# First layer: silu of a gate tile as exponential on ScalarE with sum, reciprocal and product on VectorE

### What is the reference?

```python
q, kc, vc, ks, vs, kw, vw, gate, z = jnp.split(u @ w_in, points, axis=-1)
...
o = gate[..., 0:1] * o_c + gate[..., 1:2] * o_s + gate[..., 2:3] * o_w
o = o.astype(u.dtype).reshape(b, s, NSA_WIDTH) * jax.nn.silu(z)
return o @ w_out
```

### What does the change do?

Silu on ScalarE is replaced by an exponential of -z from the bank into the tile's home in SBUF on ScalarE (`z_exponential`), and then, on VectorE, adding one, the reciprocal, and the product with the bank (`z_take`). The bank is given back after the product. On VectorE this stands at the end of the step at which ScalarE took the tile before, behind that step's score. The splits of z's weights for tiles 4 and later move from the third step of an eight to the fifth (ScalarE), and to the sixth and seventh (GpSimd). GpSimd's splits of the output weights begin three steps later. Two unused semaphores are dropped for the new one.

```diff
--- before.py
+++ after.py
@@ -197,7 +197,7 @@
 
         w_loaded = [sem(f"w_loaded{b}") for b in range(SLOTS + 1)]
         z_loaded, z_high, z_ready = [sem("z_loaded0"), sem("z_loaded1")], sem("z_high"), sem("z_ready")
-        z_done, z_taken = sem("z_done"), sem("z_taken")
+        z_done, z_exp, z_taken = sem("z_done"), sem("z_exp"), sem("z_taken")
         cmp1_low = sem("cmp1_low")
         w_high, w_ready = sem("w_high"), sem("w_ready")
         w_used = sem("w_used")
@@ -248,7 +248,7 @@
                 self.inv, self.p = sem(f"{name}_inv"), sem(f"{name}_p")
                 self.turned, self.high, self.low = sem(f"{name}_turned"), sem(f"{name}_high"), sem(f"{name}_low")
                 self.pv = sem(f"{name}_pv")
-                self.strip = [sem(f"{name}_strip0"), sem(f"{name}_strip1")]
+                self.strip = [sem(f"{name}_strip{p}") for p in range(0 if name == "mla" else 2)]
 
             def group(self, g):
                 return self.list[2 * self.branches * g][:2]
@@ -1450,12 +1450,26 @@
                 if t == KC - 1:
                     pool.sem_inc(w_ready, NSA_OUT - Z_UNIT)
 
-        def z_take(act, t):
+        def z_exponential(act, t):
 
             act.wait_ge(z_done, t + 1)
             if t >= 4:
                 act.wait_ge(nsa_flow.gated, 2 * (t - 3))
-            nc.scalar.activation(z_home(t), bank(Z_BANK), ACT.Silu).then_inc(z_taken, 1)
+            nc.scalar.activation(z_home(t), bank(Z_BANK), ACT.Exp, scale=-1.0).then_inc(z_exp, 1)
+
+        def z_take(dve, t):
+
+            z = z_home(t)
+            dve.wait_ge(z_exp, t + 1)
+            done("dve", nc.vector.tensor_scalar(z, z, 1.0, None, ALU.add))
+            settle("dve", dve)
+            done("dve", nc.vector.reciprocal(z, z))
+            settle("dve", dve)
+            nc.vector.tensor_tensor(z, bank(Z_BANK), z, ALU.mult).then_inc(z_taken, 1)
+
+        def z_half_step(t):
+
+            return KC * (t - 2) - 4 if t > 2 else 1
 
         def pair_tensor(pe, f):
 
@@ -1621,6 +1635,10 @@
                     inverse(i - 2)
                 if i < f.steps:
                     score(i)
+                if f is nsa_flow:
+                    for t in range(1, KC):
+                        if i == z_step(t) + 2:
+                            z_take(dve, t)
                 if f is mla_flow and i == 0:
                     rope_add(dve, 2)
                     rope_add(dve, 3)
@@ -1659,9 +1677,9 @@
                         compress_turned_high(act, 3)
                     for t in range(1, KC):
                         if i == z_step(t) + 2:
-                            z_take(act, t)
+                            z_exponential(act, t)
                     for t in range(2, KC):
-                        if i == (z_step(t - 2) + 3 if t > 2 else 1):
+                        if i == z_half_step(t):
                             z_high_part(act, t)
                     if 51 <= i < 59:
                         split_high(act, NSA_OUT + (i - 51) // 4, (i - 51) % 4, 4)
@@ -1745,10 +1763,10 @@
                     normalise(f.steps - 1)
                 if f is nsa_flow:
                     for t in range(3, KC):
-                        if i - z_step(t - 2) - 4 in (0, 1):
-                            z_low_part(pool, t, i - z_step(t - 2) - 4)
-                    if 53 <= i < 69:
-                        split_low(pool, NSA_OUT + (i - 53) // 8, (i - 53) % 8, 8)
+                        if i - z_half_step(t) - 1 in (0, 1):
+                            z_low_part(pool, t, i - z_half_step(t) - 1)
+                    if 56 <= i < 72:
+                        split_low(pool, NSA_OUT + (i - 56) // 8, (i - 56) % 8, 8)
                 if f is mla_flow and 16 <= i < 24:
                     split_low(pool, RUNS["mla_out"]["unit"], i - 16, 8)
                 if f is mla_flow and i == f.steps + LAG + 2:
@@ -2554,7 +2572,7 @@
             for j in range(NT):
                 act.wait_ge(bank_done, 4 * RUNS["nsa_k"]["block"] + j + 1)
                 nc.scalar.activation(split[:, KH + j * T:KH + (j + 1) * T], bank(j), ACT.Copy).then_inc(split_hi, 1)
-            z_take(act, 0)
+            z_exponential(act, 0)
             for g in range(3):
                 compress_turned_high(act, g)
             pair_scalar(act, nsa_flow)
@@ -2685,6 +2703,7 @@
             compress_softmax_vector(dve, 0)
             compress_softmax_vector(dve, 1)
             project_vector(dve, "nsa_k", low_keys)
+            z_take(dve, 0)
             for g in range(3):
                 compress_turned_low(dve, g)
             pair_vector(dve, nsa_flow)
```

### Where does the old version spend its time?

The page is one execution under the profiler, slowest core; times in us unless marked ns, Lnnn a source line. Parts: engine busy times, 40 slices in busy tenths (PEclk is TensorE's granted clock), DMA queues, the critical chain, the costliest instruction groups (busy, mean ns, idle before and its releaser), DMA issues.

```text
span 1405.3 us, 20958 instructions
## 1 busy us (share of the span) xinstructions
PE 1340.7 (95%) x7738; PEld 1095.5 (78%) x7738; DVE 658.6 (47%) x1617; ACT 748.3 (53%) x1576; POOL 760.5 (54%) x796
## 2 busy tenths in 40 slices
PE   6999989998999999999999999999999999999997
PEld 5878767776888787887788888778889887778885
DVE  4343456676351444554330011891463436887135
ACT  4253378878542465665442323893544355887252
POOL 4443256656744456665554425687555524586652
PEclk9999999999999999999999999999999999999999
DMA  6242001001424322221443223334316223002322
GB/s 234 90 151 90 30 31 61 31 29 64 149 91 150 132 79 76 90 76 61 150 180 120 90 98 111 130 112 165 105 62 229 108 89 72 2 16 102 139 90 60
DMA packets 28901, 138.66 MB, mean 99 GB/s; under 512 B 3584, under 2 KB 4096, under 8 KB 18048
## 3 DMA queue, kind: packets, MB, share of 16 engines
q1 hardware_dynamic: 15200, 98.05, 19.9%
q10 hardware_dynamic: 13600, 39.27, 8.0%
HBM read 127.86 MB, written 8.39 MB: 97 GB/s over the span
## 4 chain that ended last, share of the span: by engine, by line
PE 76%; DVE 7%; ACT 7%; POOL 4%; issue 2%; DMA 2%; SPq 0%; POOLq 0%; ACTq 0%; DVEq 0%
PE psum L524 47%; PE psum L558 9%; PE psum L1472 3%; PE psum L1429 3%; PE psum L1500 3%; PE psum L1520 3%; DVE w_free L1582 2%; PE psum L1078 2%; ACT w_free L964 2%; POOL w_lo L479 2%; PE psum L1052 2%; DMA w_raw<-in_weights 1%; PE psum L774 1%; PE psum L1485 1%; ACT x_r L1642 1%
## 5 line engine op out<-in xcount | busy, mean ns | idle before, releaser
L479 POOL TENSOR_TENSOR w_lo<-w_raw,w_hi 128x512 fp32r<-128x512 f32 (+2 forms) x163 | 389.8, 2405 | 279.8 <-ACT w_hi L468 270.1
L468 ACT ACTIVATE w_hi<-w_raw 128x2048 fp32r<-128x2048 f32 (+2 forms) x92 | 159.2, 1731 | 91.8 <-DMA w_raw<-in_weights 77.8
L524 PE MATMUL psum<-w_hi,split 128*128 128x512 f32 x608 | 195.1, 394 | 3.2 <-POOL w_lo L479 2.2
L524 PE MATMUL psum<-u_lo,w_hi 128*128 128x512 f32 (+1 forms) x428 | 169.2, 395 | 1.6 <-POOL w_lo L479 1.6
L524 PE MATMUL psum<-u_hi,w_lo 128*128 128x512 f32 (+1 forms) x428 | 166.8, 390 | 0.0
L524 PE MATMUL psum<-u_hi,w_hi 128*128 128x512 f32 (+1 forms) x428 | 166.8, 390 | 0.0
L964 ACT ACTIVATE w_free<-w_free,neg_max 128x512 f32<-128x512 f32 (+3 forms) x256 | 148.2, 584 | 10.0 <-DVE neg_max L1582 9.0
L524 PE MATMUL psum<-w_hi,u_lo 128*128 128x512 f32 (+2 forms) x352 | 134.2, 381 | 1.8 <-DVE u_lo L924 1.8
L524 PEld LDWEIGHTS psum<-w_hi,split 128*128 128x128 f32 x608 | 114.2, 188 | 27.5 <-POOL w_lo L479 3.0
L524 PE MATMUL psum<-w_hi,u_hi 128*128 128x512 f32 (+2 forms) x352 | 132.5, 377 | 0.0
L524 PE MATMUL psum<-w_lo,u_hi 128*128 128x512 f32 (+2 forms) x352 | 132.5, 376 | 0.0
(11 more groups left out here) (240 smaller groups left out, 2793.3 us busy)
## 6 DMA issues: line engine op xcount, KB each, us to landing
w_raw<-in_weights SPq DMA_DIRECT2D x83, 1024.0 KB, 4.8
x<-x_scratch ACTq DMA_DIRECT2D x12, 512.0 KB, 4.9
w_raw<-in_weights SPq DMA_DIRECT2D x10, 512.0 KB, 4.6
gain<-in_gains ACTq DMA_DIRECT2D x9, 512.0 KB, 5.2
gain<-in_strips ACTq DMA_DIRECT2D x16, 256.0 KB, 2.9
spare<-in_strips ACTq DMA_DIRECT2D x16, 256.0 KB, 2.8
x_scratch<-x ACTq DMA_DIRECT2D x8, 512.0 KB, 4.0
gain<-in_near ACTq DMA_DIRECT2D x8, 512.0 KB, 4.2
```

The lines of the kernel that those rows point to most:

```text
L468: high = nc.scalar.activation(w_hi[b][:, c], w_raw[b][:, c], ACT.Copy)
L479: low = nc.gpsimd.tensor_tensor(w_lo[b][:, c], w_raw[b][:, c], w_hi[b][:, c].bitcast(F32), ALU.subtract)
L524: mm = nc.tensor.matmul(dst, lhs, rhs, start=(a == 0 and k == 0 and (wl, ul) == (0, 1)), stop=(a + 1 == u and k + 1 == nk and (wl, ul) == ...
```

### How long did it take before?

| | |
|---|---|
| profiled execution | 1407.09 us, span 1405.3 us |
| PE busy | 1340.7 us (95%) |
| DVE busy | 658.6 us (47%) |
| ACT busy | 748.3 us (53%) |
| POOL busy | 760.5 us (54%) |
| window 254.70 to 279.50 us (one head pair, 8 steps) | PE 22.76, DVE 16.22, ACT 20.33, POOL 15.70 us busy |
| ACT_TABLE_LOAD at the silu (L1458) | 8, each 1283 ns |

### Did it help?

Slower: a run takes 2.4% more time than it did.

The changed kernel takes 1441.95 us (median, 1440.39 to 1442.6) against 1406.68 us: 1.0245 of the time before, 95% interval 1.0224 to 1.0266, so it is slower by about 35 us. Its profiled execution spans 1438.5 us.

What follows compares the result with a forecast made beforehand. The prediction took PE, waiting for z's one PSUM bank held by VectorE's three operations, as the bound: 16.5 us for tiles 2 to 6, about 7 and 2 for the others, +25, plus 8 for the clock, giving 1438 us, range 1422 to 1453.

Steps and rivals of the forecast that it cites:

- The duration of the reciprocal: VectorE, each z tile: about 6.5 ns a column by a straight line, so some 3.5 us on 512 columns.
- They begin only when the score of the step ends: VectorE's three operations start at 269.9, after the score; PE starts the next tile at about 275.0, 4.6 us later.
- Later waits of 1.2 us a round are absorbed: PE's waits behind the bank, 0.65 us and smaller ones, take up 1.2 us of the 4.6 us delay.
- 3.3 us for each of tiles 2 to 6 without the clock: PE's later start less absorbed waits: +3.3 us for each of five tiles, 16.5 us in all.
- 1.2 us each for the clock: Idle gaps of 5 us slow PE's clock in nearly every round, about 1.2 us each.
- the clock's whole term: PE's slower clock after idle gaps, over all rounds: 8 us in all.
- About 7 us for tiles 0 and 1, 2 us for tile 7: Tiles 0 and 1 add about 7 us; tile 7, after which PE waits only for VectorE's low part, about 2.
- The term for the opening: The loss at tiles 0 and 1, put at about 7 us.
- The removal of the table loads: ScalarE loses 2.6 us of loads a tile; PE could win back little more than its 2 us of idle time.
- The moved splits bring nothing or a microsecond: The moved splits fall where ScalarE and GpSimd wait, and bring nothing or a microsecond.
- The strongest case against: Reciprocal near 1 ns a column, three operations 2.2 us, time about 1404 us; within 0.5% had chance 0.06.

### Why was the prediction right?

The main cause of the slowdown, 35 us, is VectorE's reciprocal on 128x512, the middle one of the three operations (sum, reciprocal, product) that replace silu. It takes 3.35 us per tile while PE's only bank for z is held and while VectorE's next work for PE stands behind it. With the reciprocal alone left out the kernel took 1403.45 us, 38.5 us less than the changed kernel and about 4 us less than the kernel before.

- **The duration of the reciprocal, from 159 ns on 2 columns and 353 ns on 32, taken as 3.5 us on 512.** Right: 3.35 us. The three operations with their waits were put at 5.0 us and took 4.67 us (from 293.12 to 297.79).
- **They begin only when the score of the step ends, though the exponential is ready.** Right: in a round at about 295 us the exponential ended at 292.1 and the sum started at 293.12. PE's wait for the bank rose from 0.56 to 4.81 us.
- **Later waits of 1.2 us a round are absorbed.** Right: in a round of the changed kernel PE waits 0.19 us for VectorE's low part and 4.81 us for the bank, and the profile lists no other wait, where the waits of 0.65, 0.27 and 0.30 us behind the bank were before.
- **3.3 us for each of tiles 2 to 6 without the clock, and 1.2 us each for the clock.** The sum, 4.5 us, was measured as 4.6 us, but that is luck: each term was off by almost a microsecond, in opposite directions. With PE kept busy in the gaps of six tiles the kernel took 1430.47 us, 11.5 us less, where the clock's whole term had been put at 8 us, and a round fell from 29.4 to 27.3 us: the clock's part is 2.1 us. The row that the prediction drew on, eight transposes in 1.94 us where 1.09 is usual, gives 0.85 us; how 1.2 us came of it is not said. In the changed kernel more than one group is slowed: the six z matmuls behind the wait (2.90 us where they took 1.63 before) and, in three of five rounds, the twelve of the next scores (1.6 us where they take 0.95). What is left of a tile is 2.5 us instead of 3.3, though PE's listed waits in a round rose by 3.0 us (from 0.56 + 0.65 + 0.27 + 0.30 to 4.81). The moved splits work the other way: alone they shorten a round from 24.85 to 24.3 us, 0.30 us of it the last of these waits. What they do beside the reciprocal was not measured.
- **About 7 us for tiles 0 and 1, 2 us for tile 7.** 9.7 us and 1.4 us. The term for the opening was too small. Part of it is the clock again: after PE's wait of 4.04 us for tile 0's silu the twelve z matmuls took 4.58 us, where they had taken 3.00 us. With the reciprocal left out that wait was 0.66 us, and they took 3.00 us again. And PE's next wait for GpSimd, 1.25 us, stayed as long as it was, so nothing was absorbed there.
- **The removal of the table loads can win back little more than 2 us a round.** Right: with the exponential alone and nothing on VectorE the kernel took 1390.56 us, 16.6 us less than before over eight tiles, and PE was busy 24.73 of 25 us. A round fell from 24.85 to 22.3 us, 0.55 us of which the moved splits give alone.
- **The moved splits bring nothing or a microsecond.** Right for the time: by themselves they gave 1405.27 us, 0.9991 of the time before (0.9982 to 1.0001). In the trace they shortened each round by 0.55 us, which the total hardly shows.
- **The strongest case against, a reciprocal at about 1 ns a column and then no loss.** The premise was wrong: it is 6.25 ns a column. What was drawn from it is borne out in the nearest run: without the reciprocal, with 1.3 us of sum and product left where 2.2 us had been assumed for all three, the time is 1403.45 us, where 1404 us had been named.

The prediction treated the held bank as the whole of the wait. The runs show a second wait behind it: with the bank released right after the exponential the kernel still took 1420.73 us, since VectorE executes in order and the low part that PE's next transposes need stood behind z's three operations; PE waited 3.02 us there. So freeing the bank would recover 21 us, not 35. In the changed kernel this second wait is hidden behind the first (0.19 us), so leaving it out did not harm the forecast. But VectorE's three operations cost 30 us even with no bank held: 1420.73 us against 1390.56 us with the exponential alone.

The whole sum, each term a difference of two measured kernels: table loads gone and splits moved -16.6 us; sum, product and handover to VectorE +12.9 us (1403.45 - 1390.56); reciprocal +38.5 us. Together 34.8 us. Eight times 3.35 us is 26.8 us, and with the clock's 11.5 us that comes close to the 38.5; that the reciprocal's cost divides just so is not shown, since the 11.5 us leave out tiles 0 and 1 and the last wait.

The Trainium skill's page "VectorE: DVE Perf Modes", section "First, the fixed hardware budget", says that the reciprocal is made by iterated divide operations with a repeat count of 8. The traces agree in so far as it costs several times a simple operation: from 32 to 512 columns it takes 6.25 ns a column ((3353 - 353) / 480), where VectorE's subtraction from 256 to 512 columns takes 1.03 ns (420 and 683 ns). The ratio of the times is 6, not the 8 that the repeat count might suggest; the measurement decides.

The page "TensorE: Matmul & The Clock Gate" of the Trainium skill, section "Part 1: The HAM clock gate", describes a clock that is low by default and released by activity. The run with PE kept busy agrees: activity alone, with no change in the useful work, brought the granted clock of the same 28.7 us from 0.92 to 1.00.

### What carries over to other kernels?

Before moving a function off one engine, price the replacement at its full width, from two widths of the same operation in the trace: two short reciprocals on 2 and 32 columns were enough to foresee 3.35 us on 512. Put long work where neither a buffer that the bound engine waits for nor the next item that it needs stands behind it; here each of the two was worth tens of microseconds (21 us for the bank, 30 us for the queue with the bank free), they partly hide each other, and removing the first alone left more than a third of the loss. An idle gap of the matmul engine can cost more than its length: here a wait of 4.8 us cost about 2 us more through the clock.

### What did the runs show of the hardware?

- The table load took 1.283 us each time, twice at each of the tiles that ScalarE took between exponentials; the removed loads gave 14.7 us over eight tiles (1405.27 to 1390.56 us, the splits moved in both), less than the 2.6 us a tile that two loads take. PE was then busy 24.73 of 25 us.
- PE's clock: after 4.81 us of waiting the next matmuls ran at the 1.2 GHz level in all five rounds (0.43 us apart). After 1.43 us they stayed at the 2.4 GHz level in four of five rounds (0.23 us apart). After the same 3.02 us the eight transposes took 1.83, 1.52, 1.25, 1.09 and 1.09 us at five tiles. The length of one gap alone does not decide: in the kernel before, behind waits of 1.25 and 0.86 us close together, z matmuls from 177.66 us on started 0.43 us apart, and with only the splits moved, behind waits of 1.25 and 0.85 us, they stayed 0.23 us apart.
- Extra matmuls of no use shortened the kernel, by 11.5 us for 108 of them. That is a way to measure the clock's share of a stall, and a poor substitute for removing the stall.
- The sum with SBUF on both sides took 0.49 to 0.60 us for 128x512, less than the 0.69 us that the PSUM row had bounded it by.
